# Four shared 16 KB places behind the feed-forward, project, attention and output stages; a third of the output weights' low parts on GpSimd

### What does this kernel compute?

```python
h = concat([meta, x])                                   # block 1
h = h + concat([rms(s5_mixer(u)), rms(pool_mixer(v))]) @ w_out
h = h + (silu(n2 @ w_gate) * (n2 @ w_up)) @ w_down      # d_ff = 2816
x = rms(h)[:, 16:]
h = layer_norm(x)                                       # block 2
aq, ak, av, ag, gq, gk, gv, gg, glr = split(h @ w_in_2)
att = band_attention(aq, ak, av, rel_bias) * silu(ag)   # 8 heads of 64, band of 576 keys
gla = norm(gla_chunked(gq, gk, gv, log_a(glr))) * silu(gg)
r = alpha * h + concat([att, gla]) @ w_out_2
r = r + sigmoid(r @ w_ple_gate_2 + b) * (p_2 @ w_ple_2)
return layer_norm(r)
```

### Which lines change?

- Four places of [128, 4, 1024] float32 (`quarters`, 16 KB a partition each), with a second, rounded name for the same memory (`rounded`), take over the raw rings, the weight parts, the head-0 sources and the output rings of the last four stages.
- Near its end each of these stages issues loads of the next: the first projection weights and tile; head 0 of q, k, v; five of the 18 output weight pieces and the first `mix` tile. Semaphores made by `across` carry over the block's end.
- The output weights use six places in place of two; pieces 2, 5, 8, ... have their low part made on GpSimd.
- In attention, head 0 is split in quarters between the first units of work, and the last heads' result is stored in four parts. The stores of the last projection block move from GpSimd's queue to SyncE's.
- In `ssm_tables` the 16 DMAs become 4, with two on-chip copies for the rest; the bias expansion moves to ScalarE and SyncE and starts earlier.

```diff
+    def quarter(self, i):
+        plain = self.sb(self.ctx, f"quarter{i}", [P, 4, D], F32, "right")
+        self.rounded.append(self.nc.alloc_sbuf_tensor_at(
+            f"quarter{i}_rounded", [P, 4, D], F32R, offset=self.nc.sbuf_top))
+        return plain
...
 # ssm_tables
-            for s in range(CH):
+            for s in range(2):
                 e.dma_start(Mp[H * s:H * (s + 1), :, side, H * s:P],
                             K[H * side:H * (side + 1), :, 0:P - H * s]).then_inc(*landed.up())
...
+                if n == 4:
+                    e.wait_ge(*m_zero(1))
+                    e.wait_ge(*k_made(1))
+                    intra(e, 1, m2_in)
+                    e.wait_ge(*m_in(2))
+                    e.wait_ge(*m2_in(2))
+                    e.activation(tab["M"][32:64, :, 32:P], tab["M"][0:32, :, 0:P - 32],
+                                 ACT.Copy).then_inc(*m_32.up())
...
+            e.wait_ge(*m_32(1))
+            e.tensor_copy(tab["M"][64:P, :, 64:P], tab["M"][0:64, :, 0:64]).then_inc(*m_64.up())
...
 # feed_forward, SyncE
+                if J == NJ + 4:
+                    e.wait_ge(*leave.h2_st[0](1))
+                    e.wait_ge(*z_turned(32))
+                    e.dma_start(z[:, 2, :], c.h2[0:P, :]).then_inc(*first[4].up())
+                    for piece in (2, 3):
+                        e.dma_start(z[:, piece - 2, :].rearrange("p (k c) -> p k c", k=2),
+                                    first_weights(t, piece)).then_inc(*first[piece].up())
+            e.wait_ge(*gu_low(LAST + 1))
+            for piece in range(2):
+                e.dma_start(wst[:, piece, :].rearrange("p (k c) -> p k c", k=2),
+                            first_weights(t, piece)).then_inc(*first[piece].up())
...
 # project
+        w_hi, w_lo = ([c.rounded[i][:, :, :].rearrange("p a (b c) -> p (a b) c", c=W5)
+                       for i in two] for two in ((2, 0), (3, 1)))
...
+                elif what == "product" and at[0] == n_last:
+                    n, m = at
+                    cnt = number["product", n, m]
+                    if m == 1:
+                        for x in range(2):
+                            e.wait_ge(*out_st[x]((n_out - 1 - x) // 2 + 1))
+                        e.wait_ge(*product(ends[n - 1]))
+                        for y, name in enumerate(("q", "k")):
+                            for x in range(2):
+                                e.dma_start(quarters[2][AD * x:AD * (x + 1), 2 * y:2 * y + 2, :].rearrange(
+                                    "p a b -> p (a b)"), p[name][0:AD, :]).then_inc(*heads[0].up())
...
+                    e.wait_ge(*out(ring["product", n, m] + 1))
+                    e.dma_start(destination(n, m), o_sb[:, cnt % 2, :]).then_inc(
+                        *last_st[cnt % 2].up())
...
 # band_attention, SyncE
+                if u == n_units - NT:
+                    e.wait_ge(*k_low(4 * NHEAD - 4))
+                    e.wait_ge(*q_low(4 * NHEAD - 4))
+                    e.wait_ge(*v_low(2 * NHEAD - 4))
+                    for j in range(5):
+                        e.dma_start(quarters[2 + j // 4][:, j % 4, :], output_weights(c.t, j)
+                                    ).then_inc(*begun[0].up())
...
 # output_block
+        spare = (2, 3, 4, 6, 7, 5)
+        place = (0, 1) + spare + spare + spare[:4]
...
         def gpsimd(e):
+            for j in range(2, NWP, 3):
+                hi, lo = pieces[j]
+                e.wait_ge(*w_high(j + 1))
+                low_part(e, lo, raw(j), hi).then_inc(*w_low2.up())
```

More of the change, by code:

```diff
@@ L90, in loads, with across @@
         return [self.event(queue, 16) for _ in range(n)]
+    def across(self, engine):
+        sem = self.ctx.enter_context(self.nc.semaphore(f"{engine}_across{self.n_sems}"))
+        self.n_sems += 1
+        return Signal(sem, 0, 16)
     def stage(self, **programs):
@@ L176, in build @@
             w_out_stage(c, yT)
+        quarters = [c.quarter(i) for i in range(2)]
         with ExitStack() as keep:
@@ L179, in build @@
             leave = Leaving(c, keep, acc)
[L180 to L183, removed]
+            first = feed_forward(c, leave, acc, quarters)
+            quarters += [c.quarter(i) for i in (2, 3)]
+            p, heads = project(c, leave, quarters, first)
+        begun = band_attention(c, p, quarters, heads)
+        output_block(c, quarters, begun)
 def complex_product(tt, outr, outi, xr, xi, yr, yi, tmps, done=None):
@@ L641, in scalar @@
                 *v0_made.up())
+            e.wait_ge(*rel_in(1))
+            e.activation(ext[:, 0:flat_n], last(0, flat_n), ACT.Copy, scale=-1.0).then_inc(
+                *ext_made.up())
+            e.activation(ext[:, flat_n:EXT], last(-1, n_rel), ACT.Copy, scale=-1.0).then_inc(
+                *ext_made.up())
             for n in range(4):
@@ L1251, in feed_forward @@
         n_lo = c.sb(st, "n2_lo", [P, KT, HALF], F32R)
-        z = c.sb(st, "z2", [P, 3, D])
-        wst = c.sb(st, "ff_stage", [P, 3, D])
+        z, wst = (x[:, 0:3, :] for x in quarters)
         wg_hi = c.sb(st, "gate_up_hi", [P, 2, 2, D], F32R)
@@ L1259, in feed_forward @@
         f_lo = c.sb(st, "ff_lo", [P, 2, HALF], F32R)
-        sil = c.sb(st, "silu", [P, 2, W5])
-        ff = c.sb(st, "ff", [P, 2, W5])
+        sil, ff = (x[:, 3, :].rearrange("p (a b) -> p a b", a=2) for x in quarters)
         gate = t["w_gate"][0].rearrange("(k p) f -> p k f", p=P)
@@ L1271, in feed_forward @@
         leave.events()
+        first = [c.across("sp") for _ in range(5)]
         per_slot = (3, 3, 2)
@@ L1528, in feed_forward @@
         c.stage(sync=sync, gpsimd=gpsimd, scalar=scalar, vector=vector, tensor=tensor)
+    return first
 BLOCKS = (("gv", 2560, W5, "tok"), ("gqk", 2048, W5, "T"), ("gg", 3072, W5, "tok"),
@@ L1580, in gla_order, with project @@
     return at
-def project(c, leave):
+def project(c, leave, quarters, first):
     t, bank, banks, ident = c.t, c.bank, c.banks, c.ident
@@ L1632, in project @@
         leave.events()
+        heads = [c.across("sp") for _ in range(2)]
+        last_st = c.loads(2)
+        raw0 = [quarters[i][:, x, :].rearrange("p (k c) -> p k c", k=2)
+                for i, x in ((1, 0), (1, 1), (0, 0), (0, 1))]
         r_high, = c.events("act", 1)
@@ L1688, in project, with stored, destination, raw_weights @@
         ends = [ring["product", n, N - 1] + 1 for n in range(len(runs))]
-        n_out = len(number)
+        n_last = len(runs) - 1
+        n_out = number["product", n_last, 0]
+        def stored(cnt):
+            if cnt < n_out:
+                return out_st[cnt % 2](cnt // 2 + 1)
+            return last_st[cnt % 2]((cnt - n_out) // 2 + 1)
+        def destination(n, m):
+            half, (name, _, w, kind) = block(n)
+            if kind == "tok":
+                return p[name][half * HALF + m * P:half * HALF + (m + 1) * P, :]
+            cc, t0 = m // 2, half * HALF + m % 2 * W5
+            return p[name][cc * P:cc * P + min(w, P), t0:t0 + W5]
+        def raw_weights(n, piece):
+            return raw0[piece] if n == 0 else wst[:, piece % 2, :, :]
+        def weights_landed(n, piece):
+            return first[piece](1) if n == 0 else w_in[piece % 2](2 * (n - 1) + piece // 2 + 1)
         made, kv_no = {}, {}
@@ L1796, in gpsimd @@
                     leave.gpsimd(e, at[0])
-                elif what == "product":
+                elif what == "product" and at[0] < n_last:
                     n, m = at
                     cnt = number["product", n, m]
-                    half, (name, _, w, kind) = block(n)
+                    w, kind = block(n)[1][2:]
                     rows = min(w, P) if kind == "T" else P
[L1802 to L1806, removed]
                     e.wait_ge(*out(ring["product", n, m] + 1))
-                    e.dma_start(dst, o_sb[0:rows, cnt % 2, :]).then_inc(*out_st[cnt % 2].up())
+                    e.dma_start(destination(n, m), o_sb[0:rows, cnt % 2, :]).then_inc(
+                        *out_st[cnt % 2].up())
                 elif what == "gate":
@@ L1823, in scalar @@
                     n, piece = at
-                    x, ks = piece % 2, slice(2 * piece, 2 * piece + 2)
-                    e.wait_ge(*w_in[x](2 * n + piece // 2 + 1))
+                    ks = slice(2 * piece, 2 * piece + 2)
+                    e.wait_ge(*weights_landed(n, piece))
+                    if n == 1 and piece == 0:
+                        e.wait_ge(*w_low(4))
+                        e.wait_ge(*h_turned(2))
                     if n >= 2 and piece == 0:
                         e.wait_ge(*product(ends[n - 2]))
-                    e.activation(w_hi[:, n % 2, ks, :], wst[:, x, :, :],
+                    e.activation(w_hi[n % 2][:, ks, :], raw_weights(n, piece),
                                  ACT.Copy).then_inc(*w_high.up())
@@ L2051, in tensor @@
                     r = HT * half + i
-                    e.wait_ge(*h2_in[r % 2](r // 2 + 1))
```

(130 more changed lines are left out.)

138 lines of the change are left out of this document (75 added, 63 removed).

### Where does the old version spend its time?

How to read it: one execution, slowest core, us unless ns; L and a number is a source line. 1 busy time by engine, 2 the same in 40 slices (tenths; PEclk the granted TensorE clock), 3 DMA queues, 4 the chain that set the end, 5 groups by cost and what they waited for, 6 DMA issues and landing times. The chain is left out here.

```text
span 3820.7 us, 42809 instructions
## 1 busy us (share of the span) xinstructions
PE 3488.4 (91%) x17364; PEld 2836.7 (74%) x17364; DVE 1715.2 (45%) x2508; ACT 1101.7 (29%) x1854; POOL 517.0 (14%) x630
## 2 busy tenths in 40 slices
PE   7968699899999998999999899999998699779997
PEld 6854378688888876888888687777676588668886
DVE  3246544544444467444444434232232477543333
ACT  4212432211111113111111133333243466432222
POOL 1706000000000002000000012101111266011211
PEclk9989899899999999999999999999999799789998
DMA  3110032511111123111111134243322434231120
GB/s 85 50 52 1 28 110 83 176 45 49 50 50 50 50 89 126 47 42 47 48 50 50 35 127 161 94 133 113 101 90 78 132 101 111 91 115 61 60 67 23
DMA packets 214340, 293.27 MB, mean 77 GB/s; under 512 B 24576, under 2 KB 155160, under 8 KB 212096
## 3 DMA queue, kind: packets, MB, share of 16 engines
q1 hardware_dynamic: 199472, 248.84, 21.7%
q0 software_dynamic: 10192, 32.71, 2.2%
q10 hardware_dynamic: 4480, 8.98, 0.6%
HBM read 226.20 MB, written 66.25 MB: 77 GB/s over the span
## 5 line engine op out<-in xcount | busy, mean ns | idle before, releaser
L120 PE MATMUL bank<-n_hi,gate_up_lo 128*128 128x512 f32 x1408 | 547.8, 389 | 0.0
L122 PE MATMUL bank<-n_hi,gate_up_hi 128*128 128x512 f32 x1408 | 547.7, 389 | 0.0
L121 PE MATMUL bank<-n_lo,gate_up_hi 128*128 128x512 f32 x1408 | 547.7, 389 | 0.0
L1427 DVE TENSOR_TENSOR ff_acc<-ff_acc,bank 128x1024 f32<-128x1024 f32 x352 | 418.4, 1218 | 27.8 <-PE bank L122 4.1
L1415 DVE TENSOR_TENSOR ff<-silu,bank 128x512 f32<-128x512 f32 x88 | 60.5, 688 | 624.4 <-PE bank L122 611.2
L122 PEld LDWEIGHTS bank<-n_hi,gate_up_hi 128*128 128x128 f32 x1408 | 264.3, 188 | 54.9
L120 PEld LDWEIGHTS bank<-n_hi,gate_up_lo 128*128 128x128 f32 x1408 | 264.3, 188 | 54.9
L121 PEld LDWEIGHTS bank<-n_lo,gate_up_hi 128*128 128x128 f32 x1408 | 264.3, 188 | 54.8
L120 PE MATMUL bank<-down_hi,ff_lo 128*128 128x512 f32 x704 | 276.8, 393 | 17.0 <-DVE ff_acc L1427 8.5
L121 PE MATMUL bank<-down_lo,ff_hi 128*128 128x512 f32 x704 | 275.5, 391 | 0.0
L122 PE MATMUL bank<-down_hi,ff_hi 128*128 128x512 f32 x704 | 275.2, 391 | 0.0
(11 more groups left out here) (357 smaller groups left out, 7182.1 us busy)
## 6 DMA issues: line engine op xcount, KB each, us to landing
pw_stage<-in_w_in SPq DMA_DIRECT2D x56, 512.0 KB, 4.7
ff_stage<-in_w_gate SPq DMA_DIRECT2D x44, 512.0 KB, 4.0
ff_stage<-in_w_up SPq DMA_DIRECT2D x44, 512.0 KB, 5.4
ff_stage<-in_w_down SPq DMA_DIRECT2D x44, 512.0 KB, 3.4
x_ring<-in_x SPq DMA_DIRECT2D x16, 512.0 KB, 3.6
x_res<-in_x SPq DMA_DIRECT2D x16, 512.0 KB, 3.6
h<-x_res ACTq DMA_DIRECT2D x16, 512.0 KB, 2.6
z<-h SPq DMA_DIRECT2D x16, 512.0 KB, 4.3
```

The source lines that it names most:

```text
L120: e.matmul(out, lhs[1], rhs[0], start=first, stop=False)
L121: e.matmul(out, lhs[0], rhs[1], start=False, stop=False)
L122: return e.matmul(out, lhs[0], rhs[0], start=False, stop=last)
L1427: e.tensor_tensor(both, both, banks[pair][:, :, :], ALU.add).then_inc(*added.up())
```

### How long did it take before?

| | |
|---|---|
| runs | 3829.55, 3845.21, 3825.65 us |
| profiled execution | 3822.41 us, span 3820.7 us |
| mean granted TensorE clock | 0.956 of full speed |
| TensorE matmul (PE) busy | 3488.4 us, 91% |
| VectorE (DVE), ScalarE (ACT), GpSimd (POOL) busy | 1715.2, 1101.7, 517.0 us |
| DMA | 293.27 MB, 77 GB/s mean |

### What happened to the run time?

The edit saved 1.1% of the run time.

Four runs of the changed kernel gave a median of 3785.76 us (3781.56 to 3793.79), beside 3827.6 us for the kernel before (3822.71 to 3845.21, 4 runs). The ratio is 0.9885 with a 95% interval of 0.9848 to 0.9922. The profiled executions have spans of 3779.9 and 3820.7 us, 40.8 us apart.

The account below looks back on a forecast made before the run. TensorE was taken to bound the kernel, standing still at four stage starts. Attention 19, projection 12, output stage 36 and tables 8 sum to 75 us off 3829.55, so 3755 us, between 3728 and 3792 with 8 chances in 10.

Parts of the forecast that it names:

- That TensorE stands still at stage starts and early loads bring it back: Four stage starts: each stage's first loads are issued only once the stage before has ended, so TensorE waits; 75 us saved.
- Attention 19 us: Attention's start: TensorE waits 27.0 us; with head 0's sources already there, 8 us are left and 19 saved.
- projection start 12: Projection's start: TensorE waits 16.5 us for the tile of h; some 5 us of turning and splitting stay, 12 saved.
- tables 8: Tables: four DMA issues and two copies in place of eight issues ahead of ScalarE's eviction of `Er`, 8 us saved.
- I take 36 us saved: Output stage's start: 13 of 18 weight pieces still to load, 6.8 MB at 187 GB/s, 36 us saved of at most 59.
- The strongest way to the other side: SyncE's in-order queue: new waits hold back loads behind them, three stages stall 27.0 us each, costing 81 us; about 3836 us.

### Why was the prediction right in direction and too high in its gain?

The forecast was 3755 us (75 us gained, range 3728 to 3792); measured were 3785.76 us, 42 gained, inside the range but near its slow end. The main cause of the measured outcome: four stage starts gave back 60 us of TensorE's idle time (9.2 + 10.6 + 21.4 + 19.0), while matmuls that read the shared places followed each other 1 to 3% more slowly and took 22 us of it away (17.5 in the projection, 4.6 in the output stage). Set against the forecast, 17 us are missing at the output stage's start, 22 in the matmuls and 1.4 at the projection's start; the other stretches gave 6 us more than forecast.

**That TensorE stands still at stage starts and early loads bring it back** was right. With only attention's first loads put back into attention, the gap ahead of the first score grew from 5.9 to 19.1 us.

**Attention 19 us, projection start 12, tables 8** were near: 21.4, 10.6 and 9.2. But attention's 21.4 is made of two things, and the forecast named one. The early loads are worth 13.2 us. Some 7.9 us go with the last store of the projection, which went from GpSimd's queue to SyncE's: the next stage's first load followed it by 2.45 us in place of 10.3, of which GpSimd's closing DRAIN had held 10.1. That is read from traces and not tested alone, and that 19 came out near 21.4 is in part luck. For the tables the forecast looked at ScalarE's eviction of `Er`; in the kernel before, the stage's end waited 2.5 us longer, for the landing of the 16 loads of `M_intra`. The two copies, set at some 3 us without a row, took 2.76 and 1.22 us. No run took the tables' or the projection start's part of the change back.

**"I take 36 us saved" at the output stage** was mis-sized: 19.0. The forecast set bytes over rate (6.8 MB at 187 GB/s, 36 us) beside the matmuls to be done and left the order of the queue out. TensorE waited 16.4 us for the third tile of `mix`, the stage's input, whose load stood in SyncE's queue behind the loads of three parameter rows, which wait for the last weight pieces' low parts. The kernel before has the same order and waits 19.3 us for this tile, and the change left it so. Issued ahead of the weights and with nothing else changed, the load shortened the stage's start by 19.6 us, to 38.6 us less than before (84.7 to 46.0). So 36 us could be had and were lost to order. That it is about 36 is in part luck: 36 us is the time in which the forecast has the weights loaded, and no step in it leads from there to the same number saved.

**GpSimd's third of the low parts** was given no price. It was a loss: with all of them on VectorE the start is 7.4 us shorter, VectorE's low part taking 2.54 to 3.44 us beside GpSimd's and 1.22 us alone.

**That matmuls cost the same from new places** was never said, and the sum rested on it. This step failed, and 22 us with it. Measured: with 448 bytes left free above the places, so that they start at the same address modulo 2048 bytes as the projection's other operand, the projection fell from 792.2 to 774.6 us; with 992 bytes, which match the output stage's tiles, that stage's tile fell from 27.9 to 27.58 us and the projection stayed slow; and the kernel before, with nothing but 448 bytes ahead of its weight tiles, rose from 774.7 to 791.1 us in the projection. Nothing in the page before shows such a price, since all operand pairs of its long products lay at distance 0 or a multiple of 512 bytes. That the two reads of TensorE, moving operand and weights, meet in memory would explain it, but is only argued.

**The strongest way to the other side**, new waits in SyncE's queue that hold the loads behind them back and stall three stages, did not come: each of the four starts became shorter. The one load that the queue still held up, the third tile of `mix`, was held up longer before (19.3 us against 16.4), so it is a gain not made and no new cost.

### What carries over to other kernels?

When a buffer moves, write down where both operands of each long matmul then start in the partition, and try them at the same address modulo 2048: 448 unused bytes were worth 17 us of 775 here. When loads are moved ahead, walk the in-order queue behind them and ask which small load now stands behind a wait that is not its own. Giving GpSimd a share of VectorE's two-operand work can slow VectorE by more than the share. When a store that GpSimd issues ends a stage, look for what its closing DRAIN adds (10.1 us here).

### What did the runs show of the hardware?

The start-to-start time of a 128x512 matmul depended on the distance of its two operands in the partition: 226.7 ns at 0 modulo 2048 (and at multiples of 512, by which the slices of one tile step), 233.3 ns at 448 with the weights moving and 229.0 ns with them stationary, and 231 to 235 ns at 544 and 992. Which modulus below 2048 decides, and which distances other than these are slow, was not tried. Nor is it the pair of one matmul alone: in the output stage of the changed kernel the product of `ow_lo` with `mT_hi` has both operands at 1024, distance 0, and the next start still followed after 231.4 ns on average, beside 233.5 and 234.3 ns behind its two neighbours, which read the shared places. The Trainium skill, "TensorE: Matmul & The Clock Gate", section "Step-by-step: what each phase is for", says that loading the next weights does not steal read bandwidth from the running matmul, the two having ports of their own; these runs show 1 to 3% lost at some distances, and not what takes it.

The state-space stage, which none of the experiments touches, took 93 us in most profiled executions and 111.0 us in that of the 448-byte pad, 115.3 us in that of the padded kernel before. There the granted clock stayed at half (1.2 GHz) soon after the stage's start, for 51 us in the one and 61 us in the other, with TensorE busy on short products between waits. The same stretch in the changed kernel and in the run with the 448-byte pad:

```profile
297.00:348.00 51.00, 44.19 (x228) 26.42 (x230) 32.78 (x72) 14.24 (x33) 34.45 (x49) 1.00 0.00 1
```

```profile
297.00:348.00 51.00, 46.65 (x153) 26.30 (x155) 18.36 (x46) 10.22 (x22) 22.63 (x33) 0.61 0.00 0
```

At a mean clock of 0.61, 153 matmuls fit where 228 did, though TensorE counts as busier. That is 18 to 22 us of difference in a stage whose code is the same, more than either pad is worth. Executions of one kernel differ by as much (3768.35 to 3785.58 us with the 448-byte pad, 3823.19 to 3850.58 for the kernel before), but only one of each has a trace, so that this stage makes the difference there is not shown.
